# Differential attention in a three-block transformer kernel: the position bias is added on DVE, inside the pass that takes the maxima, in place of PE's bias products

**Trace summary.** How to read it: one execution, slowest core, us unless ns; L and a number is a source line. 1 busy time by engine, 2 the same in 40 slices (tenths; PEclk the granted TensorE clock), 3 DMA queues, 4 the chain that set the end, 5 groups by cost and what they waited for, 6 DMA issues and landing times.

```text
span 1445.1 us, 21452 instructions
## 1 busy us (share of the span) xinstructions
PE 1423.7 (99%) x7967; PEld 1203.3 (83%) x7967; DVE 903.8 (63%) x1057; ACT 721.3 (50%) x921; POOL 129.1 (9%) x111
## 2 busy tenths in 40 slices
PE   8999999999999999999999999999999999999999
PEld 7888888768888888888888778888888778888887
DVE  5666666767666676566644456666664776576564
ACT  5454455655454554544544344545445754354442
POOL 0000022441000010000100211000000142010000
PEclk9999999999999999999999999999999999999999
DMA  8665665325565556556654545655566412155552
GB/s 261 209 197 175 215 223 179 132 88 194 185 195 182 189 182 196 190 187 208 229 182 150 177 138 165 218 180 188 190 218 215 130 46 89 59 193 186 193 188 86
DMA packets 157771, 253.10 MB, mean 175 GB/s; under 512 B 9824, under 2 KB 101648, under 8 KB 157456
## 3 DMA queue, kind: packets, MB, share of 16 engines
q1 hardware_dynamic: 154736, 247.21, 52.4%
q10 hardware_dynamic: 2976, 5.07, 1.0%
HBM read 251.20 MB, written 1.05 MB: 175 GB/s over the span
## 4 chain that ended last, share of the span: by engine, by line
PE 92%; DVE 4%; ACT 2%; issue 1%; DMA 1%; SPq 0%; POOL 0%; DVEq 0%; ACTq 0%
PE bank L1946 26%; PE bank L1875 15%; PE bank L1876 15%; PE bank L1877 15%; PE bank L1950 14%; PE bank L1887 1%; DVE w_lo L1270 1%; PE bank L2329 1%; ACT w_hi L584 1%; DMA x<-in_x 1%; ACT room L761 1%; PE bank L2261 0%; DVE recip_lam L1459 0%; DVE kT L1641 0%; PE bank L2362 0%
## 5 line engine op out<-in xcount | busy, mean ns | idle before, releaser
L1270 DVE TENSOR_TENSOR w_lo<-raw,w_hi 128x2048 fp32r<-128x2048 f32 x226 | 517.7, 2292 | 342.4 <-ACT w_hi L584 341.8
L584 ACT ACTIVATE w_hi<-raw 128x2048 fp32r<-128x2048 f32 x229 | 437.3, 1910 | 223.2 <-PE bank L1950 142.5
L1946 PE MATMUL bank<-xT,w_hi 128*128 128x512 f32 (+1 forms) x1680 | 450.9, 391 | 0.0
L1946 PEld LDWEIGHTS bank<-xT,w_hi 128*128 128x128 f32 x1680 | 288.2, 189 | 40.0 <-DVE xT L1366 0.3
L1950 PEld LDWEIGHTS bank<-xT,w_lo 128*128 128x128 f32 x1680 | 248.8, 189 | 29.1
L1950 PE MATMUL bank<-xT,w_lo 128*128 128x256 f32 (+1 forms) x1680 | 258.0, 281 | 0.0
L1875 PE MATMUL bank<-w_hi,xT 128*128 128x512 f32 x508 | 204.5, 403 | 0.2 <-DVE xT L1835 0.2
L1877 PE MATMUL bank<-w_hi,xT 128*128 128x512 f32 x508 | 198.7, 391 | 0.0
L1876 PE MATMUL bank<-w_lo,xT 128*128 128x512 f32 x508 | 198.2, 390 | 0.0
L1877 PE MATMUL bank<-w_hi,hT_lo 128*128 128x512 f32 x500 | 194.9, 390 | 0.0
L1875 PE MATMUL bank<-w_hi,hT_hi 128*128 128x512 f32 x496 | 194.2, 392 | 0.0
(11 more groups left out here) (317 smaller groups left out, 1074.7 us busy)
## 6 DMA issues: line engine op xcount, KB each, us to landing
raw<-in_ffn_w_in SPq DMA_DIRECT2D x174, 512.0 KB, 4.7
raw<-in_ffn_w_out SPq DMA_DIRECT2D x88, 512.0 KB, 4.2
raw<-in_w_ff SPq DMA_DIRECT2D x64, 512.0 KB, 4.2
raw<-in_rt_w_in SPq DMA_DIRECT2D x48, 512.0 KB, 4.6
raw<-in_w_in SPq DMA_DIRECT2D x28, 512.0 KB, 4.8
raw<-in_da_w_in SPq DMA_DIRECT2D x24, 512.0 KB, 4.7
raw<-in_rt_w_out SPq DMA_DIRECT2D x16, 512.0 KB, 4.3
raw<-in_da_w_out SPq DMA_DIRECT2D x8, 512.0 KB, 4.1
```

The lines of the kernel that those rows point to most:

```text
L584: act.activation(w_hi[:, n % RING, :], raw[:, n % RING, :], ACT.Copy).then_inc(hi_ready, 1)
L1270: dve.tensor_tensor(w_lo[:, n % RING, :], raw[:, n % RING, :], w_hi[:, n % RING, :].bitcast(F32), ALU.subtract).then_inc(lo_ready, 1)
L1946: return pe.matmul(out, hi[:, k, cols], mov, start=j == 0 and k == 0 and not tok, stop=j == 1 and k == 3)
```

**Starting point.**

| | us |
|---|---|
| median of 3 runs | 1446.54 |
| lowest, highest | 1446.52, 1447.31 |
| profiled execution, its own time | 1446.92 |
| its span, first to last instruction | 1445.1 |

**Reference program.**

```python
slopes = 2.0 ** (-8.0 * jnp.arange(1, H + 1, dtype=jnp.float32) / H)
...
s = jnp.einsum('bhmqd,bhmkd->bhmqk', qb, k, preferred_element_type=jnp.float32)
dist = (q_pos[:, None] - key_pos[None, :]).astype(jnp.float32)
bias = jnp.where(dist >= 0, -slopes[:, None, None] * dist, -jnp.inf)
p = jax.nn.softmax(s + bias[None, :, None], axis=-1)
a = p[:, :, 0] - lmbda * p[:, :, 1]
return jnp.einsum('bhqk,bhkd->bhqd', a.astype(v.dtype), v)
```

**Modification.** DVE takes the bias product's place. `maxima` no longer reduces the bank; it calls a `tensor_tensor_reduce` that reads the bank and the table `bias`, writes -(score + bias) to `prob` in SBUF, and takes the minimum of that along the row, which is the negated maximum. ACT's exponentials read `prob` in place, with scale -1, and not the bank. PE's four bias products a head go, and with them POOL's three copies. The table is now laid out with queries on the partitions. PE may start the next head's scores when DVE (`da_max`), not ACT, has read the banks. DVE waits for `bias_full` before head 0 and for its own `da_mixed` of head i-2 before it writes `prob`. The space of `off_bias` is taken by `relu`, which shared it before.

```diff
-                pool.wait_ge(bias_full, 16)
-                pool.tensor_copy(ident_r, ident)
-                pool.tensor_copy(off_bias[:, :, :], bias[:, :, P:T])
-                pool.tensor_copy(diag_bias, bias[:, :, 0:P]).then_inc(bias_full, 1)
-                pool.wait_ge(bias_full, 17)
...
+            def biased_maximum(dst, scores, bias, low):
+
+                return dve.tensor_tensor_reduce(dst, scores, bias, -1.0, 3.0e38, ALU.add, ALU.min, low)
...
+                        if i >= 2 and m == 0:
+                            dve.wait_ge(da_mixed, 2 * (i - 1))
                         for b in range(2):
-                            cols = slice(0, P) if b == 0 else slice(P, 384)
-                            dve.tensor_reduce(neg_max[:, i % 2, 2 * m + b:2 * m + b + 1], bank[6 + m][:, cols],
-                                              AX_X, ALU.max, negate=True).then_inc(da_max, 1)
+                            cols, keys = ((slice(0, P), slice(P, T)), (slice(P, 384), slice(0, T)))[b]
+                            biased_maximum(prob[:, i % 2, m, cols], bank[6 + m][:, cols], bias[:, i, keys],
+                                           neg_max[:, i % 2, 2 * m + b:2 * m + b + 1]).then_inc(da_max, 1)
...
-                        act.activation(prob[:, i % 2, m, cols], bank[6 + m][:, cols], ACT.Exp,
+                        act.activation(prob[:, i % 2, m, cols], prob[:, i % 2, m, cols], ACT.Exp, scale=-1.0,
...
                     if i:
-                        pe.wait_ge(da_exp, 4 * (i - 1) + 4)
+                        pe.wait_ge(da_max, 4 * (i - 1) + 4)
...
-                        pe.matmul(S[m][:, P:384], qT[rows[m], i, P:T], kT[rows[m], i, :], start=False, stop=False)
-                    for m in range(2):
-                        pe.matmul(S[m][:, 0:384].rearrange("p (c n) -> p c n", c=3)[:, 0::2, :], diag_bias[:, i, :],
-                                  both, start=False, stop=False)
-                        pe.matmul(S[m][:, P:T], off_bias[:, i, :], ident_r, start=False, stop=True)\
+                        pe.matmul(S[m][:, P:384], qT[rows[m], i, P:T], kT[rows[m], i, :], start=False, stop=True)\
                             .then_inc(scores_ready, 1)
```

**Forecast.** The attention was taken as bound by the chain of ACT, DVE and POOL's splits, not PE. Head 0's -0.19 plus 4 x 0.29 gave +1.0 us on the median 1446.54, so 1447.5 us; range 1445.8 to 1449.9, 76%.

**Effect.** About level: a run takes 0.14% more time than it did.

The changed kernel takes **1448.38 us** in the median of 20 runs (1446.47 to 1452.1), the kernel before beside it 1446.49 (1446.02 to 1447.67). The ratio is 1.0014, 95% interval 1.0009 to 1.002. The shift of 0.14% is clear of noise, but it lies within the 0.2% that the prediction took as its bound for no change. The profiled execution took 1448.32 us, its span is 1446.4, the mean granted clock 0.999.

What follows compares the result with a forecast made beforehand.

Steps and rivals of the forecast that it cites:

- What bounds the kernel: In the attention, the chain of ACT, DVE and POOL's splits was to bind, so most of PE's 4.1 us saved becomes waits.
- The sign that failed: Sign to show the forecast right: turn_mix(2) starts 0.3 to 0.5 us later, the chain before it still running without PE.
- Head 0: First head: PE's saving is on the path until ACT is late; ACT's split moves from 242.73 to 242.54, gain 0.19 us.
- accumulator read: New DVE instruction after each biased maximum, two for a map: 0.125 us each, 0.25 a map, ends 0.10 and 0.44.
- The exponentials from SBUF: ACT's exponentials reading SBUF and not PSUM: 0.02 us more each, 0.04 for a map's two, ends -0.10 and +0.10.
- The heads on the path: Heads 1, 2, 4 and 6, where DVE's maxima and ACT's exponentials delay the chain: loss of 0.29 us each.
- the two inside POOL's time: Heads 5 and 7: maxima and exponentials fall within POOL's split, which holds DVE anyway; worth 0.
- Half rate: Rival: the biased maximum runs at half rate on DVE, 0.42 us more a map; +3.4 us, 1449.9; chance 12%.
- the rule on two SBUF sources: Trainium skill's rule: scalar-tensor-tensor with two non-bf16 SBUF sources runs at half throughput; by it the time would be 1449.9.
- POOL would hold the biased maximum: Rival: in heads 5 and 7 POOL's split holds DVE's biased maximum; 2.2 us a head, 1452.0 us; chance 8%.
- savings ahead of a wait are worth 0: PE's savings in heads 1 to 7 end in front of existing waits, so they were counted as worth 0.

Runs made afterwards that it cites:

- PE's half alone: The kernel before with PE's bias products left out and nothing in their place, DVE and ACT as before; 1447.12 us median, ratio 1.0005.
- two products at each head: The changed kernel with two 128-column fp32 identity products a head where the bias products stood; 1447.77 us, ratio 1.0009.

**Why the prediction was right, and where it was not.**

The time, 1447.5 for a measured 1448.38, and the verdict, no change, were right, and so was the account of what the stage waits for up to turn_mix(7). But the sum was 0.9 us too high, and a cost of 1.8 us in the median was missing. The median moved by 1.89 us, of which the changed stage explains 0.08. That it came out near the forecast is luck, and the batch has a part in it: in the three later ones the median of the changed kernel lay 0.17, 1.18 and 1.32 us above that of the kernel before.

- **What bounds the kernel.** Right. PE's half alone takes all the bias products away and is worth 0.56 us, not 4.1. Its sign came too: in the stretch PE's busy time fell by 3.6 us and its waits grew by 3.6.
- **The sign that failed.** turn_mix(2) was to start 0.3 to 0.5 us later. From the start of the split to turn_mix(2) pass 271.34 - 237.22 = 34.12 us, before 271.92 - 237.63 = 34.29: it starts 0.17 earlier. Head 0 gave more and heads 1 and 2 took less than the sum had.
- **Head 0.** Too small. Forecast was a gain of 0.19 us, ACT being late with its exponentials. From the start of DVE's split to the start of ACT's next one pass 241.88 - 237.22 = 4.66 us, before 242.73 - 237.63 = 5.10: a gain of 0.44. The step that failed is the accumulator read.
- **The accumulator read.** Taken as 0.125 us each, with 0.05 as the low end. Its row shows 0.08 us, at most 0.01 of it in the pitch: 0.55 for a map and not 0.78, nor in the 0.65 to 0.95 that was to show the forecast right. The forecast sought its size in ACT's read and in a 128x1 operation; neither bears on it.
- **The exponentials from SBUF.** The term of 0.02 us each is right for their own duration (396 and 495 ns, 371 and 477 before), but not for the sequence. From the first exponential of head 0 to the end of the last read pass 1.87 us (240.10 to 241.97), before 1.72 (240.49 to 242.21): 0.15 for the two maps of a head, where the sum had 0.08 for both and charged a head on the path with 0.04. It is about what heads 1 and 2 pay.
- **The heads on the path.** Forecast 0.29 each for heads 1, 2, 4 and 6. Between the recip_lam of one head and of the next pass, before and after: 11.12 and 11.26, 11.50 and 11.65, 4.96 and 5.22 (to recip_lam(4)), and 4.73 and 4.89 to recip_lam(6) from the end of the stalled one. So 0.14, 0.15, 0.26 and 0.16, the right four, at 0.7 us in all where 1.16 stood. Head 3 and the two inside POOL's time give 0.02 to 0.08 back each. Sum of the stage: +0.08 us where +0.97 was forecast. The term that was mis-sized most is the accumulator read, 0.25 a map against 0.02.
- **The rivals.** Half rate is excluded by 420 ns for 256 columns, 4 ns over rows 8 (below), and the rule on two SBUF sources did not come into play, as the rows had it. The 267 ns that the prediction sets against L1468 are not from rows 8, which give 2 x 141 = 282; nothing hangs on it. That POOL would hold the biased maximum the trace of the changed kernel does not decide: no biased maximum is seen to start inside POOL's split there, the nearest being at 289.19 with the split at 289.20. The trace with two products at each head decides it, where POOL's split starts at 290.48 and takes 4.59 us, and all four of head 5 start inside it and take their usual time (rows below). In the changed kernel L1454 ends with POOL both times (291.59 + 2.21 = 293.80 and 304.22 + 2.22 = 306.44), as said.
- **What was missing.** The prediction said that savings ahead of a wait are worth 0. It did not ask what a longer wait costs. Rows 3 and the 1.00 of the clock in the page held the hint only in part: the trace of before was an execution without a fall. The three high executions with a fall behind turn_mix(7) take 13.59 to 13.77 us from the end of recip_lam(7) to the residual, and the eleven others 12.11 to 12.25, so a fall there costs about 1.5 us, one in the mixer 3.1. With 35 of 54 high times and not 37 of 131, the typical run of the changed kernel is a high one and that of the kernel before is not. The range held because 0.1 and a fall fit into it, not by reasoning.

DVE's first and last biased maximum of head 5 with two products at each head:

```profile
290.54 0.29 DVE L1301 CUSTOM_DVE_ANT_0 room<-bank,bias 128x128 f32<-128x128 f32 x1 [1.16 <-PE bank L2126]
...
291.31 0.42 DVE L1301 CUSTOM_DVE_ANT_0 room<-bank,bias 128x256 f32<-128x256 f32 x1
```

DVE's groups by shape in the changed kernel (count | busy us, mean ns), for the read and the rate:

```profile
L1301 DVE CUSTOM_DVE_ANT_0 room<-bank,bias 128x256 f32<-128x256 f32 x16 | 6.7, 420 | 0.0
L1301 DVE DVE_READ_ACCUMULATOR2_ANT neg_max<- 128x1 f32 x32 | 2.6, 83 | 0.0
```

**What to carry to other kernels.**

Read for whom the spared engine waits next: of PE's 4.1 us 3.6 became waits of PE, and the cost on the path of the engine that took the work over was as large as the 0.56 us that reached the end. When TensorE's waits grow, compare distributions of times and not only a median or one trace, since a median can jump between two groups of times when their shares change. Distances between marks in the trace that every execution passes show which stage lost the time. And when a small DVE instruction takes microseconds, see what POOL does beside it, then move the long POOL instruction, not the form of the short one: that was worth 1.8 us here, more than the whole change.

**What the runs showed of the hardware.**

- The biased maximum, bank and `bias` in, SBUF out, with a running minimum, takes 420 ns at 256 columns and 286 at 128, against 416 for the plain reduction of the bank at 256; reading its accumulator takes 83 ns and adds no more than 0.01 us to the distance between two of them.
- While POOL subtracts 128x2048 from and to SBUF (4.57 us), a DVE instruction whose two inputs both lie in SBUF stands till its end, in both forms tried: recip_lam, 128x2, took 1.4 to 2.4 us, by how much of the split was left, and 0.16 or 0.23 outside it. The biased maximum and head_normed, whose first input is a bank, and the reciprocal, with one input, were not held.
- TensorE's granted clock fell from 2.4 to 1.2 GHz for 3 to 7 us (an estimate from the granted clock of the windows) behind waits of PE, in the same program at 284, at 309 or near 1187 us, in other executions not at all. It cost 1.4 to 1.65 us in the attention and 3.1 in the mixer. What decides between two executions of one kernel is open; no run here was made to vary it.
